# Output projections of a four-layer trunk moved into a stage per layer, as Strassen products over two token tiles

**Profiler page.** One profiled execution on the slowest core, in us unless ns is written; L12 is line 12 of the kernel. 1 busy time (PEld: TensorE's weight loads), 2 busy tenths in 40 slices (PEclk: granted clock), 3 DMA queues, 4 the chain that ended last, 5 costly groups with the idle time before them and its releaser, 6 DMA issues.

```text
span 1912.2 us, 45483 instructions; the slowest of 8 cores (1897.0 to 1912.2 us)
## 1 busy us (share of the span) xinstructions
PE 1845.2 (96%) x15676; PEld 1312.8 (69%) x15676; DVE 1313.3 (69%) x2159; ACT 1289.1 (67%) x2727; POOL 590.0 (31%) x733
## 2 busy tenths in 40 slices
PE   5999999899999999999999999999999999999997
PEld 3677777666677677677677777776676767767764
DVE  2765756786776677768865656567776767767787
ACT  5955455576777777768875555556677777677786
POOL 2668833121111111111136786322111111111111
PEclk9999999999999999999999999999999999999999
DMA  8540312443112121223442221225322121221122
GB/s 181 126 78 14 68 34 45 73 73 78 33 31 55 30 55 32 43 41 43 83 81 45 39 45 35 45 51 89 62 49 52 33 54 29 38 50 31 43 72 85
DMA packets 105538, 107.11 MB, mean 56 GB/s; under 512 B 90080, under 2 KB 92512, under 8 KB 98272
## 3 DMA queue, kind: packets, MB, share of 16 engines
q0 software_dynamic: 11856, 63.64, 19.0%
q1 hardware_dynamic: 93456, 40.56, 9.1%
HBM read 138.45 MB, written 8.39 MB: 77 GB/s over the span
## 4 chain that ended last, share of the span: by engine, by line
PE 86%; DMA 4%; issue 3%; DVE 3%; ACT 2%; POOL 2%; SPq 0%; ACTq 0%; DVEq 0%; POOLq 0%
PE ps L438 86%; DMA hnT<-hnb 2%; POOL SA L477 1%; DVE hnb L472 1%; DMA W<-wpack 1%; ACT hnb L466 1%; DMA kd<-ke 1%; ACT sg L466 1%; POOL SB L477 1%; DVE h L477 0%; DVE Y L477 0%; ACT U L466 0%; ACT rstd L466 0%; DVE h L472 0%; DVE SA L472 0%
## 5 line engine op out<-in xcount | busy, mean ns | idle before, releaser
L438 PE MATMUL ps<-hnT,W 128*128 128x256 bf16 (+1 forms) x9216 | 967.8, 262 | 7.0 <-DVE Y L477 2.7
L438 PEld LDWEIGHTS ps<-hnT,W 128*128 128x128 bf16 x9216 | 821.8, 98 | 137.9 <-issue 13.1
L477 POOL TENSOR_TENSOR o<-o 128x256 bf16<-128x256 bf16 (+3 forms) x264 | 144.7, 548 | 536.8 <-ACT o L466 519.0
L472 DVE SCALAR_TENSOR_TENSOR h<-ps,rs,h 128x512 f32<-128x512 f32 x256 | 191.4, 748 | 125.4 <-ACT rs L466 102.7
L438 PE MATMUL ps<-W,yT 128*128 128x512 bf16 x1024 | 248.4, 378 | 3.6 <-DVE yT L477 3.5
L438 PE MATMUL ps<-W,Y 128*128 128x512 bf16 x1024 | 237.7, 381 | 14.0 <-DVE h L477 9.0
L438 PE MATMUL ps<-W,hnT 128*128 128x512 bf16 (+1 forms) x1088 | 249.2, 382 | 1.0 <-issue 0.8
L477 POOL TENSOR_TENSOR SA<-U 128x1080 f32<-128x1080 f32 (+7 forms) x72 | 138.7, 1927 | 252.1 <-ACT U L466 154.2
L477 DVE TENSOR_TENSOR h<-h,ps 128x512 f32<-128x512 f32 x256 | 173.3, 683 | 54.6 <-PE ps L438 48.4
L466 ACT ACTIVATE Sb<-S,el 128x512 bf16<-128x512 f32 x256 | 184.1, 719 | 38.4 <-DVE S L472 31.1
L466 ACT ACTIVATE sg<-ps 128x512 f32<-128x512 f32 (+1 forms) x144 | 78.4, 544 | 170.2 <-PE ps L438 168.9
(11 more groups left out here) (84 smaller groups left out, 2118.2 us busy)
## 6 DMA issues: line engine op xcount, KB each, us to landing
W<-wpack POOLq DMA_DIRECT2D x55, 1024.0 KB, 8.1
h<-x SPq DMA_DIRECT2D x16, 512.0 KB, 7.7
out<-h SPq DMA_DIRECT2D x16, 512.0 KB, 2.6
W<-wpack POOLq DMA_DIRECT2D x10, 512.0 KB, 7.9
gbc<-gains SPq DMA_DIRECT2D x5, 512.0 KB, 5.7
kd<-ke SPq DMA_TRANSPOSE x128, 2.3
hnT<-hnb SPq DMA_TRANSPOSE x48, 3.3
wg<-wg2p POOLq DMA_DIRECT2D x8, 64.0 KB, 5.2
```

Source lines behind the costliest of these rows:

```text
L438: ins = e.matmul(o_, lhsT=l_, rhs=r_, start=st, stop=sp_)
L472: P.op("dve", lambda e: e.scalar_tensor_tensor(out=out_, in0=a, scalar=s, in1=b, op0=op0, op1=op1), reads, writes, dve_dur(free_n(out_)) + ...
L477: P.op(eng, lambda e: e.tensor_tensor(out=out_, in0=a, in1=b, op=op), reads, writes, dve_dur(n) if eng == "dve" else n * 1.75 + 150.0, 100.0)
```

**Starting point.**

| | before |
|---|---|
| time, median of 3 runs | 1911.03 us |
| profiled execution, its own time / span | 1913.76 / 1912.2 us |
| spans of the 8 cores | 1897.0 to 1912.2 us |
| PE busy | 1845.2 us, 96% |
| DVE busy | 1313.3 us, 69% |
| ACT busy | 1289.1 us, 67% |
| POOL busy | 590.0 us, 31% |
| PE on the chain that ended last | 86% |
| mean granted clock of TensorE, core 0 | 0.993 |

**Task.**

```
B, S, D = 8, 2048, 1024;  16 meta tokens go ahead: L = 2064;  d_inner = 2048;  4 layers
for i in 0..3:                     # even: pool_mixer, odd: gla_mixer
    h = h + mixer(rmsnorm(h, norm[i]))
out = rmsnorm(h, final_norm)[:, 16:]

pool_mixer(h):                     # 4 groups of 512 channels, windows 2, 4, 8, 16
    u, z = split(h @ w_in)         # 1024 -> 2 x 2048
    t = trailing_mean_w(u) - u     # per group, over tokens
    y = (t @ w_grp per group) * scale * silu(z)
    return y @ w_out               # 2048 -> 1024, the output projection

gla_mixer(h):                      # 4 heads, dk 256, dv 512
    q, k, v, z, glr = split(h @ w_in)
    log_a = log_sigmoid(glr @ w_gate2 + b) / 16
    per chunk:  o = mask(qe @ ke.T) @ v + qe @ S;   S = decay * S + kd.T @ v
    y = rmsnorm_per_head(o) * head_norm * silu(z)
    return y @ w_out               # 2048 -> 1024, the output projection
```

**Modification.** The output projection leaves the units. Each unit now stores its part of the activations y (bfloat16, after the gate and, in the GLA layers, after the head's norm) to a tensor Yd in DRAM. When the last unit of a layer is done, a stage `out_phase` goes through eight pairs of token tiles: it loads both tiles' y (2048 channels), takes them as a 2 x 2 block matrix (two tiles by two halves of the channels), and forms the product with w_out (2 x 2 blocks of 1024 x 512) by Strassen's seven products, each of eight 128x512 matmuls. Five of the sums of activation blocks are formed per pair by VectorE, five sums of weight blocks once per layer (`wo_sums`). The seven products are added into h in place: four additions by VectorE of two 512-column quarters each; two products are copied out of PSUM by ScalarE and added by GpSimd. The next layer's norm follows each pair.

Further: weights are in eight slots of a pool, loaded when a slot is free, and SBUF is laid out anew. In the pooling layers ScalarE's Silu takes the place of Exp, Ln, Exp and a product, and the reciprocal root of the token norms is a GpSimd power. One step of the windowed sums (d = 8) goes from GpSimd to VectorE. In the GLA layers half of the scaled state's copy (Sb) goes from ScalarE to GpSimd, and the head's norm is applied to y by GpSimd before the store, where it was a scalar of the addition into h. The scheduler's deadlines are in every other round worked back from a TensorE order without gaps.

```diff
+    def rsqrt(reads, writes, out_, in_):
+        n = free_n(out_)
+        P.op("dve", lambda e: e.tensor_scalar(out=out_, in0=in_, scalar1=EPS, scalar2=None, op0=ALU.add), reads, writes, 80.0, 100.0)
+        P.op("pool", lambda e: e.tensor_tensor(out=out_, in0=out_, in1=half[:, 0:n], op=ALU.pow), writes + [b_eps], writes, 150.0, 100.0)
+
     def rms(i, k):
-        act([hb[i]], [b_hnb[k], b_stat[i]], hnb[k][:, :], h[:, i - 1, :], AF.Square, accum=ssb[:, i:i + 1])
-        act([b_stat[i], b_eps], [b_stat[i]], rstd[:, i:i + 1], ssb[:, i:i + 1], AF.Ln, scale=1.0 / D, bias=epsc[:, 0:1])
-        act([b_stat[i]], [b_stat[i]], rstd[:, i:i + 1], rstd[:, i:i + 1], AF.Exp, scale=-0.5)
+        act(hb[i], [b_hnb[k], b_stat[i]], hnb[k][:, :], h[:, i - 1, :], AF.Square, scale=D ** -0.5, accum=ssb[:, i:i + 1])
+        rsqrt([b_stat[i]], [b_stat[i]], rstd[:, i:i + 1], ssb[:, i:i + 1])
...
+    def y_store(t_, u, src, rd, sem):
+        dma("sp", sem, Yd[t_ - 1][:, u * 512:(u + 1) * 512], src, rd, [b_Yd[t_ - 1][u]], 131072)
...
-                        sg = T["sg%d" % k]
-                        sgb = A["sg%d" % k]
-                        act([bank[b]], [sgb], sg[:, :, 0:n], pz, AF.Exp, scale=-1.0, psum=True)
-                        act([sgb], [sgb], sg[:, :, 0:n], sg[:, :, 0:n], AF.Ln, bias=1.0)
-                        act([sgb], [sgb], sg[:, :, 0:n], sg[:, :, 0:n], AF.Exp, scale=-1.0)
-                        tt("dve", [bank[b], sgb], [A[Yn]], Y[:, 2 * k:2 * k + 2, 0:n], pz, sg[:, :, 0:n], ALU.mult)
+                        act([bank[b]], [A[Zn]], Z[:, 2 * k:2 * k + 2, 0:n], pz, AF.Silu, psum=True)
...
-                        tt("pool", [A[sn]], [A[dst]], T[dst][:, :, a:e_], T[sn][:, :, a:e_], T[sn][:, :, a - d:e_ - d], ALU.add)
+                        tt("dve" if d == 8 else "pool", [A[sn]], [A[dst]], T[dst][:, :, a:e_], T[sn][:, :, a:e_], T[sn][:, :, a - d:e_ - d], ALU.add)
...
-                def outp(gi=gi, Yn=Yn, Y=Y, Wo=Wo, s=s, tiles=tiles, c0=c0):
-                    for t_ in tiles:
-                        o = 0 if t_ == 0 else tile_col0(t_) - c0
-                        if t_ == 0:
-                            b = out_bank()
-                            pm = PS[b][:, 0:128].rearrange("p (k t) -> p k t", k=8)
-                            mm([A[Yn], Wb[s][2]], [bank[b]],
-                               [(pm[:, kc, :], Wo[:, oc, kc * 128:(kc + 1) * 128], Y[:, oc, 0:16], oc == 0, oc == 3)
-                                for kc in range(8) for oc in range(4)])
-                            tt("dve", [bank[b], hb[0]], [hb[0]], hmf, hmf, PS[b][:, 0:128], ALU.add)
-                        else:
-                            for half in range(2):
-                                b = out_bank()
-                                mm([A[Yn], Wb[s][2]], [bank[b]],
-                                   [(PS[b][:, :], Y[:, oc, o:o + 128], Wo[:, oc, half * 512:(half + 1) * 512], oc == 0, oc == 3)
-                                    for oc in range(4)])
-                                hh = h[:, t_ - 1, half * 512:(half + 1) * 512]
-                                tt("dve", [bank[b], hb[t_]], [hb[t_]], hh, hh, PS[b][:, :], ALU.add)
...
+                    for k, (t_, o, m) in enumerate(offs_of(bi)):
+                        if t_ > 0:
+                            y_store(t_, u, Yt[:, k, :, :].rearrange("p f m -> p (f m)"), [A[Yn]], "yw%d%d" % (par, k))
...
+                if gi == 3 and bi == 8:
+                    wo_sums((6, 2))
                 window()
-                pend.append(outp)
-                while len(pend) > (1 if last and bi >= 4 else 2):
-                    pend.pop(0)()
-                if last and bi >= 3:
-                    glr_block(bi - 3, 4)
-                if bi == 4 and ui + 1 < len(units) and units[ui + 1][0] % 2 == 0:
+                if bi == 6 and gi < 3:
                     fold(ui + 1)
-                if gi == 1 and bi == 0 and li + 1 < n_layers:
-                    gla_consts((li + 1) // 2)
-                if gi == 0 and bi == NB - 1:
-                    load_gain(min(li + 1, 4))
-        if nxt is not None:
+                if gi == 3 and bi == 4:
+                    wo_sums((4, 5))
+                if gi == 3 and bi == 5:
+                    meta_out(li)
+                    wo_sums((1,))
...
+            if gi < 3:
+                give(("c", ui), ("z", ui))
+        for _ in out_phase(li):
+            pass
...
+    def wo_sums(keys):
+
+        for key, x, y, op in ((4, 0, 3, ALU.add), (5, 0, 1, ALU.add), (1, 1, 3, ALU.subtract), (6, 2, 3, ALU.add), (2, 2, 0, ALU.subtract)):
+            if key in keys:
+                k = take(("wo", key)) if key > 3 else wslot[("wo", key)]
+                x, y = wslot[("wo", x)], wslot[("wo", y)]
+                for c in range(0, 4096, 2048):
+                    tt("dve", [Wb[x], Wb[y]], [Wb[k]], Ws[k][:, c:c + 2048], Ws[x][:, c:c + 2048], Ws[y][:, c:c + 2048], op, fast=True)
...
+    def out_phase(li):
+
+        last = li == n_layers - 1
+        sl = {k: wslot[("wo", k)] for k in range(7)}
+        Bv = {k: Ws[x][:, :].rearrange("p (kc n) -> p kc n", kc=8) for k, x in sl.items()}
+        B11, B12m, B21m, B22, Bd, Bt, Bb = range(7)
+        na, nb = ("Yra", "Yrb") if li % 2 == 0 else ("Yrd", "Yrc")
+        Ya, Yb = T[na], T[nb]
+        crot = [0]
+        wpend.extend(unit_pieces(4 * li + 4) if not last else [])
+
+        def pieces():
+            while wpend and (p == 7 if wpend[0][0] == "wg" else free):
+                load_piece(wpend.pop(0), [P.last_pe] if p == 1 else [])
+
+        def comb(x, y, op):
+            cn = "c%d" % (crot[0] % 6)
+            crot[0] += 1
+            rd = {id(b): b for b in (x[1], y[1])}
+            tt("dve", list(rd.values()), [A[cn]], T[cn][:, :, :], x[0], y[0], op, fast=True)
+            return T[cn], A[cn]
+
+        for p in range(8):
+            ta, tb = 2 * p + 1, 2 * p + 2
+            for t_, yn in ((ta, na), (tb, nb)):
+                dma("sp", yn, T[yn][:, :, :].rearrange("p k m -> p (k m)"), Yd[t_ - 1], b_Yd[t_ - 1], [A[yn]], 524288)
+            A11, A12 = (Ya[:, 0:8, :], A[na]), (Ya[:, 8:16, :], A[na])
+            A21, A22 = (Yb[:, 0:8, :], A[nb]), (Yb[:, 8:16, :], A[nb])
+            hp = h[:, ta - 1:tb, :].rearrange("p t (c n) -> p (t c) n", c=2)
+            hq = [hb[ta][0], hb[ta][1], hb[tb][0], hb[tb][1]]
+
+            def prod(b, x, w):
+                mm([x[1], Wb[sl[w]]], [bank[b]],
+                   [(PS[b], x[0][:, kc, :], Bv[w][:, kc, :], kc == 0, kc == 7) for kc in range(8)])
+
+            def pick(ap, i, j):
+                return ap[:, i:j + 1:j - i, :]
+
+            def addh(i, j, b, c=None):
+                bufs = hq[i:j + 1]
+                src = PS[b].unsqueeze(1).to_broadcast([128, 2, 512]) if c is None else psum[:, b:c + 1, :]
+                tt("dve", [bank[b]] + ([] if c is None else [bank[c]]) + bufs, bufs, pick(hp, i, j), pick(hp, i, j), src, ALU.add)
+
+            def side(b, k, plus, minus):
+                mn = "m%d" % k
+                act([bank[b]], [A[mn]], T[mn][:, :], PS[b], AF.Copy, psum=True)
+                for q, op in ((plus, ALU.add), (minus, ALU.subtract)):
+                    tt("pool", [A[mn], hq[q]], [hq[q]], hp[:, q, :], hp[:, q, :], T[mn][:, :], op)
+
+            def m3():
+                prod(2, A11, B12m)
+                addh(1, 3, 2)
+
+            def m4():
+                prod(0, A22, B21m)
+                addh(0, 2, 0)
+
+            def m1(x):
+                prod(1, x, Bd)
+                addh(0, 3, 1)
+
+            def m5(x):
+                prod(5, x, B22)
+                side(5, 0, 1, 0)
+
+            def m2(x):
+                prod(6, x, B11)
+                side(6, 1, 2, 3)
+
+            if p == 1:
+                pieces()
+            if p == 0:
+                m5(comb(A11, A12, ALU.add))
+                m2(comb(A21, A22, ALU.add))
+                yield
+                m1(comb(A11, A22, ALU.add))
+                m3()
+                yield
+                load_gain(min(li + 1, 4))
+                if not last:
+                    after_tile(li, 0)
+                    if li % 2 == 0:
+                        gla_consts((li + 1) // 2)
+                s6 = comb(A21, A11, ALU.subtract)
+                prod(4, s6, Bt)
+                s7 = comb(A12, A22, ALU.subtract)
+                m4()
+                prod(3, s7, Bb)
+            else:
+                s1 = comb(A11, A22, ALU.add)
+                s5 = comb(A11, A12, ALU.add)
+                m3()
+                m4()
+                s2 = comb(A21, A22, ALU.add)
+                s6 = comb(A21, A11, ALU.subtract)
+                s7 = comb(A12, A22, ALU.subtract)
+                if p == 7:
+                    give(("wo", B12m), ("wo", B21m))
+                    pieces()
+                m1(s1)
+                m5(s5)
+                m2(s2)
+                prod(3, s7, Bb)
+                prod(4, s6, Bt)
+            addh(0, 3, 3, 4)
```

(131 more changed lines are left out.)

321 lines of the change are left out of this document (159 added, 162 removed).

**After the run.** Change in run time: +10.9%.

The changed kernel takes 2121.72 us (median of 10 runs) where the kernel before takes 1912.6 us in the same rounds: the ratio is 1.1087, with a 95% interval of 1.1067 to 1.1108. The prediction was 1882 us. Some executions run slower as a whole, at a lower clock on one die; the ratios leave these out, the medians include them.

The account below looks back on a forecast made before the run. The prediction took TensorE to bound the kernel where the change acts. From 1911 us it took 61 for matmuls and 8 for gaps, and added 40 for waits and the new stage: 1882 us, range 1848 to 1932 us.

Parts of the forecast that it names:

- the units' waits: In pooling and GLA units: waits that come back once the projections no longer fill time, 15 us for each kind.
- A matmul taken away is time taken away.: Output projections: TensorE bounds, so 256 fewer matmuls at 0.237 us save 61 us if the other engines keep up.
- the saved eighth: Output projections: one product in eight goes, leaving 1792 of 2048 matmuls, 61 us off TensorE.
- the 0.237 us: Output projections: time of one matmul, from 486.1 us for 2048 matmuls.
- Four additions of about 1.3 us, five sums and two norms per pair, near the 13 us of the 56 matmuls: New output stage: VectorE's work per pair is near TensorE's 13 us; with the stage's edges, 10 us added.
- About 1 us in each of 32 blocks: Pooling units: an 8.5 us chain against 7.5 us of matmuls per block, some 15 us added after buffers and weight fold.
- A longer norm chain through ScalarE and GpSimd holds single buffers at a shorter period: 15 us: GLA units: the longer norm chain keeps single buffers occupied while the period is shorter, 15 us added.
- fill some of the gaps between layers: New output stage: the next layer's norm of the first tiles ends early and fills gaps, an estimated 8 us saved.
- The other side: GLA chain 0.4 us over on 128 tiles, plus VectorE stalls in all 32 pairs: 1940 us; chance of slower 0.25.
- The 6.5 us: GLA units: the time TensorE then needs per tile, which the chain with its single product tile might exceed.

Follow-up runs that it names:

- the separation alone: The changed kernel with a plain output stage instead of Strassen and the scaled state's copy wholly on ScalarE: 2021.47 us, ratio 1.0539 to the kernel before.

**Why the prediction was wrong.**

**The main cause** is that the output projections were not only work but filler, and that the waits which appear without them were priced far too low. The prediction named this and gave the units' waits 30 us, 15 us for each kind of layer. In the kernel before, TensorE did the projections between a unit's other matmuls while the unit's slower chains ran, and those chains cost nothing: it was idle 3.5 us in 1268 us of units. With the projections in a stage of their own, the units show their chains' time and the projections are paid on top. With Strassen replaced by plain products in that stage and the scaled state's copy put back on ScalarE, so that TensorE had the output matmuls of before and no engine was over 93% busy, the kernel still took 2021.47 us, 1.0539 times before (1.0491 to 1.0587): about 103 of the 209 us. Of the 107 us between the two profiled spans, 83 are TensorE's idle time (150 against 67 us), and most of it lies in the units: 66 us in 1348 us of them. The other 24 us are longer busy time, at a mean granted clock of 0.976 against 0.993. From the other side, the kernel before with its output projections left out took 1647.63 us: TensorE's busy time fell by 404 us and the kernel by only 268, since 138 us of idle time appeared, 27 of them a wait of that run's own at the end of a layer.

The run that isolated the separation still had its way through DRAM, the Silu and the other small moves in it; they were not tried one by one, except the head norm's product, below. In the pooling units they are not needed to explain the waits: the chain is shorter than before (9.80 against 10.96 us per block with window 16), and with the projections left out of the kernel before, its chain unchanged at 10.96 us, TensorE was idle 7.6 of 50 us there, where it had been idle for none of 48 us. For the 28 us in the GLA units it stays open how much is due to them.

In the terms of the sum: the separation was to cost 15 + 15 - 8 = 22 us and cost about 103; Strassen in the stage was to give 61 - 10 = 51 us and cost 73, against plain products; the state's copy was not priced and cost 27 us with the plain stage. These make 203 of the 209 us.

**"A matmul taken away is time taken away."** That was the step that carried the forecast, 61 us for the 256 matmuls that Strassen saves, and it failed twice. First, it was read from a GLA stretch in which TensorE was busy 95.85 of 96 us; but that stretch is full because it contains the projections, so it can't say what the stage with them, or the stretch without them, is bound by. Second, in the new stage VectorE is the bound: it was busy 99.89 of 106 us. With plain products the kernel was 73 us faster than with Strassen (2048.34 us against 2121.72), with 256 matmuls more. With the copy on ScalarE in both, Strassen with VectorE doing all additions and plain products came out alike, 2023.65 and 2021.47 us: TensorE was busy 41 us less with Strassen and idle 47 us more. So the saved eighth bought nothing even without the contention told next. The 61 us were also too many, if not by much: in the plain stage 32 such matmuls in an unbroken row take 6.91 us, 0.216 us each, which makes 55 us for 256 as an estimate; the 0.237 us came from groups whose busy times overlap with others.

**"Four additions of about 1.3 us, five sums and two norms per pair, near the 13 us of the 56 matmuls"**, priced at 10 us with the edges. The operations were counted rightly, but the sums and norms were given no price of their own, and GpSimd's new additions beside them were left out. A sum of two bfloat16 blocks of 1024 columns takes 0.68 us when GpSimd is still, and took 1.75 us while GpSimd was adding side products into h: the two engines took turns, and each sum lost 1.75 - 0.68 = 1.07 us. With the same side products added by VectorE itself, straight from PSUM, the sums fell to 0.69 us and the kernel to 2102.93 us, although VectorE had 2.7 us more per pair to do. The Trainium skill, page "SBUF — State Buffer", section "Who interferes with whom", states that a VectorE instruction with two SBUF inputs contends with a GpSimd instruction that reads SBUF, and calls the port pair that they share an exclusive lock. This case agrees: the sums have both inputs in SBUF and stretch, while the additions from PSUM, with one input in SBUF, stay at 1213 ns per 1024 columns in the same stages (1221 ns in a stage without GpSimd's additions).

**"About 1 us in each of 32 blocks"** of the pooling units, some 15 us after buffers. The mechanism was right, the size and the place were not. For window 16 the chain through GpSimd and VectorE has a period of 9.80 us per block, not 8.5, against 7.5 us of matmuls: a GpSimd sum listed at about 2.0 us takes 3.03 us when it meets VectorE's two-input operations, a copy of 0.24 us takes 1.23 us, and GpSimd waits 1.47 us per block for VectorE's step. Before the change the period was 10.96 us and was hidden behind a TensorE that was busy throughout. In the run with the separation alone TensorE was idle 38 us in the pooling units, 27 of them with window 16; with window 8, from which the prediction worked, it waited 3 us in the second pooling layer.

**"A longer norm chain through ScalarE and GpSimd holds single buffers at a shorter period: 15 us"**, in the GLA units. The price was too low and the largest part that was found lies elsewhere. Moving the norm's product from GpSimd to VectorE changed nothing (2066.56 against 2073.42 us, both with the copy below put back). What cost was half of the scaled state's copy, given to GpSimd: 1.59 us there against 0.72 us on ScalarE, on the path from one chunk's state to the next; VectorE's state update waited 80 us for it. Put back, it gave 48 us with Strassen and 27 us with the plain stage (2048.34 to 2021.47). The prediction did not price it.

**The norms that end early and "fill some of the gaps between layers"**, 8 us. No gain shows: TensorE's idle time went from 67 to 254 us. With the plain stage and the copy back it waited 18.6 us for transposes of the normalized activations, against 3.3 us before.

**The other side** was named, 1940 us, with a chance of one in four: waits in the GLA units, 0.4 us more than 6.5 us per tile, and VectorE stalls in the output stage. Its signs were right, but it was 29 us above before, a seventh of the measured 209 us. The 6.5 us stand in no row; in the changed kernel a tile took 7.2 and 7.5 us in the two GLA layers (first to last chunk). It gave the pooling units nothing beyond the 15 us, and the output stage still kept its saved 61 us in it.

**What to carry to other kernels.**

Before moving work off an engine that is full, ask what the other engines' chains would take per step without it: the period of the slowest chain (each hand-over and each stretched operation in it) against the bounding engine's remaining work, not the busy share. Work that is interleaved with latency-bound chains is worth less than its duration when it is removed, here 268 us for 404 us of busy time, and it has to be paid again where it is put.
An arithmetic saving on the bounding engine that is paid in elementwise operations elsewhere has to be summed on the paying engine for that stage, at durations with its neighbour running.

**What the runs showed of the hardware that was not expected.**

- GpSimd's product of a 128x512 float32 tile with a per-partition scalar into bfloat16 took a median of 1562 ns, ScalarE's copy with a scale of the same shape 712 ns.
- VectorE's two-input sums took 1.75 us while GpSimd's additions ran, and 0.68 us right after; four GpSimd additions took 7.14 us meanwhile. Each sum lost 1.07 us, more than the 0.68 us in which VectorE makes one such addition itself from PSUM, so moving the side products to GpSimd to relieve VectorE did not pay.
- The granted clock was lower where TensorE waited: a mean of 0.993 in the profiled core of the kernel before, 0.954 after, 0.976 with the separation alone. In the last of these it was 1.00 from 100 to 130 us, where TensorE was busy throughout, and 0.83 from 180 to 200 us, where it was busy 14.62 us after and between waits; the two levels are 1.2 and 2.4 GHz.
